# A decoder trunk on one core: the low parts of the attention weights on VectorE alone

## The diff under test

GpSimd's share of the low part becomes nothing for the attention and output-projection chunks, and VectorE makes all 1024 elements in one operation. In the first group of the query projection both keep their half; the later groups stay with GpSimd alone. The counts of semaphores are adjusted: nobody waits for GpSimd's low part where it makes none.

```diff
-    POOL_KK = 1
...
+    def pool_share(l, i):
+
+        return 0 if i < WQ_SLOT[l] else HK if not dve_shares(l, i) else HK // 2
...
                             sp.wait_ge(hi_done, h - SLOTS + 1)
-                            sp.wait_ge(lo_pool, h - SLOTS + 1)
+                            if pool_lows(h - SLOTS + 1) > pool_lows(h - SLOTS):
+                                sp.wait_ge(lo_pool, pool_lows(h - SLOTS + 1))
...
-                share = POOL_KK if dve_shares(l, i) else HK
+                share = pool_share(l, i)
+                if not share:
+                    return
                 pool.wait_ge(hi_done, h + 1)
...
                 pe.wait_ge(hi_done, h + 1)
-                pe.wait_ge(lo_pool, h + 1)
+                if pool_lows(h + 1) > pool_lows(h):
+                    pe.wait_ge(lo_pool, pool_lows(h + 1))
...
-                v.tensor_tensor(w_lo[:, r, POOL_KK:HK, :], raw[:, r, POOL_KK:HK, :],
-                                w_hi[:, r, POOL_KK:HK, :].bitcast(F32), ALU.subtract).then_inc(lo_dve, 1)
+                k0 = pool_share(l, n // 2)
+                v.tensor_tensor(w_lo[:, r, k0:HK, :], raw[:, r, k0:HK, :], w_hi[:, r, k0:HK, :].bitcast(F32), ALU.subtract).then_inc(lo_dve, 1)
```

More of the change, by code:

```diff
@@ L107, in dve_shares, with lows_before, pool_lows @@
         return i < WQ_SLOT[l] + CH
+    def pool_share(l, i):
+        return 0 if i < WQ_SLOT[l] else HK if not dve_shares(l, i) else HK // 2
+    def lows_before(h, shares):
+        return sum(shares(l, i) > 0 for l in range(DEPTH) for i in range(len(STREAM[l])) for half in range(2)
+                   if 2 * (C0[l] + i) + half < h)
     def dve_lows(h):
-        return sum(dve_shares(l, i) for l in range(DEPTH) for i in range(len(STREAM[l])) for half in range(2)
-                   if 2 * (C0[l] + i) + half < h)
+        return lows_before(h, dve_shares)
+    def pool_lows(h):
+        return lows_before(h, pool_share)
     def finished(l, i):
```

## The program it belongs to

```python
for i in range(DEPTH):                                   # DEPTH = 2
    if i % 2 == 0:
        mix = sliding_window_gqa(x, a_w_qkv[j], a_sinks[j], a_w_o[j])      # qkv = x @ w_qkv; ...; o @ w_o
    else:
        mix = differential_attention(x, b_w_qkv[j], ..., b_w_o[j], lambda_init)
    x = layer_norm(ALPHA * x + mix, ln1_g[i], ln1_b[i])
    ffn = peer_ffn(x, peer_w_q[i], peer_subkeys[i], peer_u[i], peer_v[i])  # q = x @ w_q; top 16 of 128 x 128 experts
    x = layer_norm(ALPHA * x + ffn, ln2_g[i], ln2_b[i])
```

## Baseline

| what | before |
|---|---|
| time, median of 3 | 3546.36 us |
| profiled execution | 3545.36 us, span 3543.3 us |
| busy in the span: TensorE, VectorE, ScalarE, GpSimd | 2052.3, 2693.7, 939.1, 1992.9 us |
| GpSimd low parts, L445, x264 | 487.9 us, mean 1856 ns |
| VectorE low parts, L1062, x216 | 166.7 us, mean 778 ns |
| chain of waits, 120 to 220 us: ACT prob L621, ACT w_hi L550, DVE rd L1142, DVE w_lo L1062 | 13.4, 9.4, 9.4, 5.5% |
| VectorE before its low parts, waiting for the high part, 120 to 220 us | 25.5 us |
| experts: DVE ring L1270, share of the chain of the whole span | 27% |

### Profiler output for the unedited kernel

How to read it: one execution, slowest core, us unless ns; L and a number is a source line. 1 busy time by engine, 2 the same in 40 slices (tenths; PEclk the granted TensorE clock), 3 DMA queues, 4 the chain that set the end, 5 groups by cost and what they waited for, 6 DMA issues and landing times.

```text
span 3543.3 us, 37949 instructions
## 1 busy us (share of the span) xinstructions
PE 2052.3 (58%) x11260; PEld 1842.3 (52%) x11260; DVE 2693.7 (76%) x3790; ACT 939.1 (27%) x2025; POOL 1992.9 (56%) x1382
## 2 busy tenths in 40 slices
PE   7888620003203699997899898520013103799995
PEld 7767620003202688886888777510013103688884
DVE  3754999999999855556466655999999999755556
ACT  3544200039504300000445443200049405200000
POOL 4336876666786444433644346876666785334444
PEclk9999865556555799998899999755555555899997
DMA  6344899999999899998554454899999998899996
GB/s 211 108 132 142 310 351 382 383 376 382 388 421 333 310 378 366 376 366 325 178 150 149 131 166 154 314 359 383 374 382 382 393 422 310 324 365 377 378 379 250
DMA packets 260469, 1094.85 MB, mean 309 GB/s; under 512 B 25728, under 2 KB 26368, under 8 KB 193280
## 3 DMA queue, kind: packets, MB, share of 16 engines
q0 software_dynamic: 147456, 805.37, 58.6%
q1 hardware_dynamic: 110880, 283.15, 23.7%
q10 hardware_dynamic: 2016, 4.93, 0.4%
HBM read 1090.73 MB, written 2.10 MB: 308 GB/s over the span
## 4 chain that ended last, share of the span: by engine, by line
DVE 49%; DMA 20%; PE 15%; issue 8%; POOL 4%; ACT 2%; POOLq 0%; DVEq 0%; SPq 0%; ACTq 0%
DVE ring L1270 27%; DMA vring<-in_peer_v_dram,idxs 19%; DVE ps L1317 7%; PE ps L816 5%; PE ps L817 5%; PE ps L818 5%; POOL ring L465 3%; DVE onehot L1303 2%; DMA ring<-in_peer_u_dram,idx 1%; ACT prob L621 1%; DVE topi L1205 1%; DVE pos L1205 1%; ACT w_hi L550 1%; DVE top L1202 1%; DVE best L1202 1%
## 5 line engine op out<-in xcount | busy, mean ns | idle before, releaser
L1270 DVE CUSTOM_DVE_ANT_0 ring<-ring,xt 128x2048 f32<-128x2048 f32 x512 | 1172.1, 2345 | 11.8 <-DMA ring<-in_peer_u_dram,idx 8.8
L465 POOL DMA_INDIRECT ring<-in_peer_u_dram,idx x512 | 949.8, 1855 | 395.3 <-issue 203.7
L1317 DVE SCALAR_TENSOR_TENSOR ps<-vring,act,ps 128x1024 f32<-128x1024 f32 x456 | 587.6, 1289 | 413.0 <-DMA vring<-in_peer_v_dram,idxs 402.3
L985 PE MATMUL ps<-spread,vblk 128*128 (+1 forms) x4096 | 886.3, 380 | 1.4 <-ACT spread L697 1.4
L985 PEld LDWEIGHTS ps<-spread,vblk 128*128 128x128 f32 x4096 | 779.3, 190 | 108.1 <-ACT spread L697 1.8
L483 POOL DMA_INDIRECT vring<-in_peer_v_dram,idxs x456 | 439.3, 963 | 611.9 <-DVE ps L1317 531.6
L445 POOL TENSOR_TENSOR w_lo<-raw,w_hi 128x512 fp32r<-128x512 f32 (+1 forms) x264 | 487.9, 1856 | 436.4 <-ACT w_hi L550 416.4
L958 PE MATMUL ps<-ident,pickf 128*128 128x128 f32 x8 | 2.8, 448 | 886.4 <-DVE act L1291 886.4
L958 PEld LDWEIGHTS ps<-ident,pickf 128*128 128x128 f32 x8 | 1.2, 203 | 887.2 <-DVE act L1291 887.2
L816 PE MATMUL ps<-xT_hi,w_hi 128*128 128x256 f32 x1312 | 392.6, 299 | 113.2 <-POOL w_lo L445 96.8
L970 PE MATMUL ps<-onehot 128*128 128x128 f32 x1024 | 233.9, 421 | 333.5 <-ACT spread L697 203.3
(11 more groups left out here) (156 smaller groups left out, 2438.5 us busy)
## 6 DMA issues: line engine op xcount, KB each, us to landing
vblk<-in_peer_v_dram SPq DMA_DIRECT2D x256, 512.0 KB, 6.6
raw<-in_b_w_qkv_dram SPq DMA_DIRECT2D x96, 512.0 KB, 3.8
raw<-in_peer_w_q_dram SPq DMA_DIRECT2D x64, 512.0 KB, 4.6
raw<-in_a_w_qkv_dram SPq DMA_DIRECT2D x40, 512.0 KB, 3.8
raw<-in_a_w_o_dram SPq DMA_DIRECT2D x32, 512.0 KB, 3.9
raw<-in_b_w_o_dram SPq DMA_DIRECT2D x32, 512.0 KB, 4.5
ring<-in_peer_u_dram,idx POOLq DMA_INDIRECT x512, 9.4
vring<-in_peer_v_dram,idxs POOLq DMA_INDIRECT x456, 6.9
```

The costliest lines, as they stand in the source:

```text
L465: pool.indirect_dma_start(out=ring[:, r, :], out_offset=None, in_=peer_u.rearrange("l e d -> (l e) d"), in_offset=bass.IndirectOffsetOnAxi ...
L985: last = pe.matmul(ps[:, c // 2, (c % 2) * T * P:(c % 2 + 1) * T * P], vblk[:, r, c * P:(c + 1) * P], spread[:, :, at_, :], start=first an ...
L1270: v.tensor_tensor_reduce(ring[:, r, :], ring[:, r, :], xt[:, t, :], 1.0, 0.0, ALU.mult, ALU.add, act8[:, r:r + 1]).then_inc(slot_free, 1)
L1317: v.scalar_tensor_tensor(out=acc, in0=vslot(j), scalar=act[:, t, bass.ds(it * stride + col + r, 1)], in1=acc, op0=ALU.mult, op1=ALU.add).t ...
```

## Measured

Faster: a run takes 0.99% less time than it did.

| | before | after |
|---|---|---|
| time, median | 3546.44 us (3545.69 to 3550.54, 4 runs) | 3510.94 us (3506.85 to 3520.28, 4 runs) |
| ratio after / before | | 0.9901, 95% interval 0.9877 to 0.9925 |
| profiled execution: time, span | 3545.36, 3543.3 us | 3507.01, 3504.9 us |
| VectorE busy in the span | 2693.7 us | 2723.2 us |
| GpSimd busy in the span | 1992.9 us | 1665.0 us |

About 35 us are gained, 1%. A stage is counted here from VectorE's first low part of the layer's x to TensorE's first (layer 0) or last (layer 1) transpose of the sub keys. The two stages together gain 41.8 us in the profiled pair, whose spans differ by 38.4 us: the small rest is given back outside the attention.

The account below looks back on a forecast made before the run. TensorE was taken as almost the limit in attention, with layer 0's gaps from a VectorE-ScalarE loop. Layer 0 7 us less, layer 1 4 to 5 less, first low parts 1 more: some 10 less, 3536 us, range 3525 to 3546.

Parts of the forecast that it names:

- Who holds whom: Layer 0's 128x4 add takes 1239 ns against 166 for one of the same size, read as GpSimd holding up VectorE.
- The added work: VectorE's 200 widened low parts: 1.22 us each, 0.53 us more, some 106 us over all, mostly filling VectorE's waiting time.
- The 1 us that it added for the first low parts of each layer: The first three low parts of each layer stand before the first matmul: 1 us more.
- What it gives back: Attention steps: 1.07 us less in about 13 of layer 0's 16; 0.88, perhaps 0.2 more, in layer 1's 16.
- TensorE is the chain for over half of the time: Layer 1's attention: with TensorE as the chain that long, the 16 steps gain only about 4 to 5 us.
- The other side: Slow small operations not from GpSimd: 32 steps pay 0.53 us once or twice, about 3560 us; chance of slower 0.11.

## Afterwards

### Why the direction was right and the size wrong

Measured: 3510.94 us against 3546.44, ratio 0.9901 (0.9877 to 0.9925), 35 us less. The forecast was 3536 us, 10 us less, with a range of 3525 to 3546 that does not hold the result. The main cause of the gain: GpSimd's subtractions, which read SBUF, held up VectorE for as long as they ran, and through it TensorE. With a GpSimd subtraction put back beside each wide low part, for which nobody waited, the kernel took 3557.78 us where before took 3551.01 on the same chip, and all of the gain was gone.

**Who holds whom: right.** The forecast read an add of 128x4 elements that took 1239 ns, beside another of the same size that took 166, as VectorE waiting for GpSimd. After the change it takes 155 ns, and 1000 ns with the subtraction put back. The Trainium skill, "SBUF — State Buffer", section "Who interferes with whom", says that a VectorE instruction with two SBUF inputs contends with a GpSimd instruction that reads SBUF, and not with one that only writes it. The runs agree: with two GpSimd memsets, which only write, in place of the subtraction, the kernel kept its gain within the noise (ratio 0.9908, 0.9883 to 0.9934), and a 128x512 multiply with two SBUF operands took 692 ns, as with GpSimd idle. The one-operand multiplications are another case: the memsets held them too, 475 ns in layer 0 against 348 with GpSimd idle, and that stage took 6.1 us more.

**The added work: estimated well, and not free.** 1.22 us was forecast for VectorE's low part of 1024 elements, 1.22 was measured. The forecast let it cost 11 to 12 us on the chain. With VectorE's operation back at 512 elements (the other half left out), the kernel was 16 us faster where GpSimd subtracted beside it and 17 us where GpSimd was idle, good to about 7 and 10 us; in the profiled executions the two attention stages were 22 and 9 us shorter. The forecast lies within that. The 1 us that it added for the first low parts of each layer came in layer 1 alone, where TensorE's first wait for a low part grew from 2.1 to 3.2 us; in layer 0 it did not grow.

**What it gives back: the term that failed.** The forecast took, for what the end of GpSimd's work gives back, the 1.07 us of one add in each of 13 attention steps of layer 0, and in layer 1 half of 16 times 1.08 us, together about 22 us. GpSimd's presence was worth 41 to 42 us: that is what the kernel gained when the subtraction beside was taken away and all else left, once with 512 and once with 1024 elements on VectorE. Two things were left out:

- The other operations that were held as well. In layer 0 the 32 multiplications of 128x256 probabilities took 519 ns on average and take 348, 5.5 us together; the stage gained 15.3 us where 7 were forecast. That they are on the chain is seen with the memsets beside: these held little but the multiplications in layer 0, and the stage was 6.1 us longer. The forecast used the few rows with the largest ratio instead of adding up everything that shrinks: over the kernel VectorE had 76 us of holds, of which the forecast's operations have about 34.
- How they bunch, and TensorE's clock. "TensorE is the chain for over half of the time" was used as a discount for layer 1, 4 to 5 us; its stage gained 26.5. The forecast looked at 1700 to 1800 us, where TensorE was busy for 98.72 of 100 us; from 1900 to 2000 it was busy for 89.51. The holds that cost most stood where three GpSimd subtractions followed one another and TensorE waited for VectorE: three gaps of TensorE of 5.4 us, and behind each a stretch of about 5 us at the lower clock (0.52 granted behind the first). With the change made in only 12 chunks of layer 1, around these gaps, the kernel was 22 us faster (ratio 0.9937, 0.9920 to 0.9954) and the stage 22.9 us shorter: 13.0 us of waiting, 7.4 us of clock and 2.5 us that are not accounted for. An average over the stage shows neither. The Trainium skill, "TensorE: Matmul & The Clock Gate", section "What's actually happening", has the clock gate set by how busy TensorE has been lately; this trace agrees in that the lower level stands behind idle stretches and nowhere else in this part of the stage.

**One wait less: not in the sum.** With GpSimd still at work beside a low part of 512 elements on VectorE, but nobody waiting for it, the kernel took 3540.46 us against 3551.01 (ratio 0.9973, 0.9957 to 0.9989): some 10 us, 4 to 15, for the wait on GpSimd's half and a stand-in subtraction that is slightly shorter.

**The other side.** The forecast's way to a slower kernel was that the slow small operations do not come from GpSimd, which would leave the added work alone, 3560 us. (By the forecast's own terms, 0.53 us once in each of 32 steps is 17 us, and twice 34 us, so 3563 to 3580 us with no discount.) They do come from it. The kernel with GpSimd's subtraction put back beside the wide low part has both costs, and came to 6 us more than before.

Measured terms: -10 (no wait for GpSimd's half) - 42 (no GpSimd beside) + 17 (wider operation) = -35 us. Each term is the step from one kernel to the next between before and after, so they meet the total by construction, and each carries its own 6 to 10 us of uncertainty. What is not settled: how much of the first term belongs to the slightly shorter stand-in subtraction (1.04 us undisturbed, the real one 1.25), and whether the other two terms add or depend on each other.

### What to carry to other kernels

Sharing one elementwise operation with two SBUF operands between VectorE and GpSimd gave no parallel time here: the two halves ended after 1.81 us and VectorE alone needed 1.22, and the operation behind them was held as well. Look for small VectorE operations with a time far from that of their size, take all groups and not just the worst, and see where in time they stand: if TensorE has an idle stretch behind them, look at its granted clock once it works again, and count that too, but not the low clock while it stands, which is already in the wait.

### What the runs showed of the hardware

- The hold lasts until the other engine's instruction ends and works both ways: GpSimd's subtraction, 1.25 us by itself, took 1.77 when it began 0.04 us behind VectorE's of 0.69, and the four-element operation behind took 1.23. The 12 such operations of layer 0 that stand beside a single subtraction all ended within 0.03 us of its end.
- Operations of VectorE with one operand in PSUM, reduces and reciprocals were not touched: 412 and 413 ns for the bias of 128x256, 687 and 686 for the maximum over 128x512, 178 and 178 for the reciprocal, before and after, though they ran beside GpSimd's subtractions before.
- GpSimd's writes alone hold the one-operand multiplications of SBUF data (128x256: 475 against 348 ns in layer 0, 407 against 350 in layer 1) and the two-operand ones not at all (692 and 692).
- A gap of 5.4 us in TensorE's work was followed by about 5 us in which its 128x512 matmuls started 0.43 us apart instead of 0.23; gaps of 1.1 us at the same places left the clock at 1.00.
